# Expert outputs returned to the tokens in pairs, and expert weights stored in runs of 8 KB

**Profile.** The page is one execution under the profiler, slowest core; times in us unless marked ns, Lnnn a source line. Parts: engine busy times, 40 slices in busy tenths (PEclk is TensorE's granted clock), DMA queues, the critical chain, the costliest instruction groups (busy, mean ns, idle before and its releaser), DMA issues.

```text
span 2688.8 us, 68645 instructions
## 1 busy us (share of the span) xinstructions
PE 2450.0 (91%) x30207; PEld 2033.0 (76%) x30226; DVE 1909.9 (71%) x2306; ACT 1577.9 (59%) x2106; POOL 367.3 (14%) x180
## 2 busy tenths in 40 slices
PE   6999998999999999999999999988989889898988
PEld 5866766878867777776667787677888888888877
DVE  5676664345455566667654364499999999999997
ACT  5454344243453344535452334588888888888886
POOL 0000001000000000000020000024322423334231
PEclk9999999999999999999999999999999999999999
DMA  6511221233546454211211334489999999999996
GB/s 210 161 49 50 69 74 25 64 110 102 170 152 210 142 165 120 81 50 49 79 41 49 117 110 135 151 306 390 384 384 388 389 387 385 386 382 391 385 389 224
DMA packets 304056, 531.43 MB, mean 198 GB/s; under 512 B 18544, under 2 KB 145776, under 8 KB 303376
## 3 DMA queue, kind: packets, MB, share of 16 engines
q1 hardware_dynamic: 303616, 525.99, 55.5%
q10 hardware_dynamic: 144, 1.05, 0.1%
HBM read 524.91 MB, written 2.10 MB: 196 GB/s over the span
## 4 chain that ended last, share of the span: by engine, by line
PE 50%; DVE 35%; ACT 7%; issue 6%; DMA 1%; POOLq 0%; ACTq 0%; POOL 0%; DVEq 0%; SPq 0%
DVE arena L3054 24%; PE bank L905 10%; PE bank L751 5%; PE bank L1422 4%; PE bank L1375 4%; PE bank L781 3%; PE bank L1438 2%; DVE yacc L3062 2%; PE bank L873 2%; PE bank L690 2%; PE bank L863 2%; PE bank L925 2%; PE bank L785 1%; PE bank L793 1%; PE bank L1526 1%
## 5 line engine op out<-in xcount | busy, mean ns | idle before, releaser
L3054 DVE TENSOR_TENSOR arena<-ring,arena 128x2048 bf16<-128x2048 f32 x334 | 828.9, 2525 | 1.6 <-ACT arena L2241 1.5
L2241 ACT ACTIVATE arena<-ring 128x2048 bf16<-128x2048 f32 x334 | 636.6, 1911 | 96.4 <-PE bank L1526 27.1
L1526 PE MATMUL bank<-arena 128*128 128x0 bf16 x10752 | 490.8, 209 | 97.2 <-DVE arena L3054 91.7
L1526 PEld LDWEIGHTS bank<-arena 128*128 128x128 bf16 x10752 | 478.1, 99 | 110.6 <-DVE arena L3054 100.3
L1676 POOL TENSOR_TENSOR arena<-yacc,arena 128x512 bf16<-128x512 f32 x112 | 307.9, 2759 | 946.8 <-ACT arena L2264 946.7
L905 PE MATMUL bank<-feat,ring 128*128 128x256 f32 x1408 | 365.1, 396 | 21.0 <-ACT arena L1738 16.9
L905 PEld LDWEIGHTS bank<-feat,ring 128*128 128x128 f32 x1408 | 254.2, 192 | 81.4 <-issue 26.1
L1543 PEld LDWEIGHTS bank<-arena 128*128 128x128 bf16 x5376 | 237.8, 98 | 22.3 <-issue 21.2
L1543 PE MATMUL bank<-arena 128*128 128x0 bf16 x5376 | 244.9, 206 | 7.1 <-issue 3.9
L1745 ACT ACTIVATE arena<-bank 128x256 f32<-128x256 f32 (+1 forms) x164 | 72.3, 441 | 211.2 <-PE bank L751 85.5
L1653 POOL TENSOR_TENSOR arena<-arena 64x512 f32<-64x512 f32 x16 | 22.4, 1401 | 1011.8 <-ACT arena L1885 859.4
(11 more groups left out here) (409 smaller groups left out, 3969.2 us busy)
## 6 DMA issues: line engine op xcount, KB each, us to landing
ring<-in_moe_w_gate SPq DMA_DIRECT2D x112, 1024.0 KB, 8.3
ring<-in_moe_w_up SPq DMA_DIRECT2D x112, 1024.0 KB, 7.9
ring<-in_moe_w_down SPq DMA_DIRECT2D x112, 1024.0 KB, 8.3
ring<-in_w_in SPq DMA_DIRECT2D x76, 1024.0 KB, 5.2
ring<-in_xa_w_kv SPq DMA_DIRECT2D x16, 1024.0 KB, 5.7
ring<-in_ffn_w_gate SPq DMA_DIRECT2D x11, 1024.0 KB, 6.0
ring<-in_ffn_w_up SPq DMA_DIRECT2D x11, 1024.0 KB, 5.9
ring<-in_ffn_w_down SPq DMA_DIRECT2D x11, 1024.0 KB, 6.6
```

Source lines behind the costliest of these rows:

```text
L1526: m = mm(o, w[k // 4][wi][:, k % 4, col:col + P], xg[:, e % 2, xi, k, :].shape_from_register(width[e % 2]), start=i == 0 and k == 0, stop= ...
L2241: sc.activation(w_parts[b][0], ring[:, b * FFN_SLOT:(b + 1) * FFN_SLOT], ACT.Copy).then_inc(S["w_hi"], 1)
L3054: v.tensor_tensor(w_parts[b][1], ring[:, b * FFN_SLOT:(b + 1) * FFN_SLOT], w_parts[b][0], ALU.subtract).then_inc(S["w_lo"], 1)
```

**Starting point.**

| what | value |
|---|---|
| median of 3 runs | 2696.84 us (2689.96 to 2696.93) |
| profiled execution: time, span | 2690.97 us, 2688.8 us |
| busy over the whole span: TensorE, VectorE, ScalarE, GpSimd | 91%, 71%, 59%, 14% |
| HBM read | 524.91 MB |
| low parts of expert weights, VectorE (L3054) | 334 of 2525 ns |
| scatter products, TensorE (L1573), 1850 to 2650 us | 112, 55.1 us busy |
| additions of a scatter round, VectorE (L3069), 1850 to 2650 us | 28 of 676 ns |

**Computes.**

```python
def swiglu(h, w_gate, w_up, w_down):
    return (jax.nn.silu(h @ w_gate) * (h @ w_up)) @ w_down

def moe_swiglu(h, router, w_gate, w_up, w_down):
    logits = (h @ router).astype(jnp.float32)
    top_val, top_idx = lax.top_k(logits, TOP_K)            # TOP_K = 2
    top_p = jax.nn.softmax(top_val, axis=-1)
    gates = jnp.einsum('btk,btke->bte', top_p, jax.nn.one_hot(top_idx, N_EXPERTS, dtype=jnp.float32))
    out = jnp.zeros(h.shape, jnp.float32)
    for e in range(N_EXPERTS):                             # 8 experts, hidden width 3584
        out = out + gates[..., e:e + 1] * swiglu(h, w_gate[e], w_up[e], w_down[e])
    return out.astype(h.dtype)
...
        if l % 2 == 0:
            x = x + swiglu(h, ffn_w_gate[i], ffn_w_up[i], ffn_w_down[i])
        else:
            x = x + moe_swiglu(h, moe_router[i], moe_w_gate[i], moe_w_up[i], moe_w_down[i])
    return rms_norm(x, final_norm)
```

**Change tried.** Experts 1 and 2, 3 and 4, 5 and 6 return to the tokens together: while the second of a pair is not done, the first one's turned output and slot matrix are kept (`yb` and `GT` have two buffers each), and the four scatter rounds then accumulate both experts' products in the bank, eight matmuls in place of four, with one addition to `xt`. Experts 0 and 7 stay alone. There are 20 rounds in place of 32, with the same products. The second `yb` takes the tile `memf`, so the final norm's gain moves to a free part of the ring's tensor. Apart from that, the weights of the experts lie in HBM in the order of the chunks, so that each partition of a 1 MB load reads one run of 8 KB, where gate and up had runs of 2 KB and down of 4 KB.

```diff
@@ -333,6 +333,9 @@
         yT = view(arena, NORM_AT, KT, T)
         yb = feat[:, :, :].rearrange("p a b -> p (a b)").rearrange("p (a d) -> p a d", a=TT)
         mk, rm = area(TT, NE), area(TT, NE)
+        spare = FFN_BUFS * FFN_SLOT
+        GT, yb = [GT, view(ring, spare, TT, T)], [yb, memf[:, :, :].rearrange("p a b -> p (a b)").rearrange("p (a d) -> p a d", a=TT)]
+        fn_w = ring[:, spare + TT * T:spare + TT * T + D]
         cnt, widths = area(NE), area(NE).bitcast(mybir.dt.int32)
 
         def C(name, a=0, b=None):
@@ -479,18 +482,16 @@
                 yield [(0, (w // P, D), rows(d[f:f + w]), 0, P)]
 
 
-        def moe_chunks(n, e):
-
-            f = n % STEPS * FE_STEP
+        def moe_chunks(n):
+
             for w in (me_g, me_u):
                 for h in range(2):
-                    yield view_of((4, FE_STEP)), rows(w[0, e])[:, 4 * h:4 * h + 4, f:f + FE_STEP]
-
-        def down_chunks(n, e):
-
-            f = n % STEPS * FE_STEP
+                    yield w[2 * n + h]
+
+        def down_chunks(n):
+
             for h in range(2):
-                yield view_of((2, D)), rows(me_d[0, e, f + 256 * h:f + 256 * h + 256])
+                yield me_d[2 * n + h]
 
         def used(n, phase):
 
@@ -510,6 +511,10 @@
         SIDE = {(1, 0): ("y", 0), (1, 1): ("y", 1), (1, 2): ("y", 2), (2, 0): ("y", 3), (2, 1): ("w", 0),
                 (2, 2): ("s", 0), (3, 0): ("s", 1), (3, 1): ("s", 2), (3, 2): ("s", 3)}
         SIDE.update({(4 + i // 3, i % 3): ("g", i) for i in range(8)})
+
+        def set_of(e):
+
+            return [i for i in range(NE) if (i + 1) // 2 == (e + 1) // 2]
 
         def side_round(n, point):
 
@@ -517,12 +522,9 @@
             kind, r = SIDE.get((f, point), (None, 0))
             if kind == "g":
                 return (kind, e + 1, r) if e < NE - 1 else (None, 0, 0)
-            if kind is not None and e:
+            if kind is not None and e and (kind != "s" or set_of(e - 1)[-1] == e - 1):
                 return kind, e - 1, r
             return None, 0, 0
-
-        def view_of(shape):
-            return lambda b: view(ring, b * FFN_SLOT, *shape)
 
         class Stream:
             def __init__(self):
@@ -655,20 +657,20 @@
 
             def load_moe(chunks):
 
-                for dst, src in chunks:
+                for src in chunks:
                     b = ring_free(1, base)
-                    sp.dma_start(dst(b), src).then_inc(S[f"slot{b}"], 16)
+                    sp.dma_start(slot_ap(b), src).then_inc(S[f"slot{b}"], 16)
 
             for n in range(NE * STEPS):
-                load_moe(moe_chunks(n, n // STEPS))
+                load_moe(moe_chunks(n))
                 if n == 0:
 
                     sp.wait_ge(S["x_new"], 20)
-                    sp.dma_start(memf[:, 0:4, :].rearrange("p a b -> p (a b)"),
+                    sp.dma_start(fn_w,
                                  final_norm.partition_broadcast(P)).then_inc(S["par_dma"], 16)
                 else:
-                    load_moe(down_chunks(n - 1, (n - 1) // STEPS))
-            load_moe(down_chunks(NE * STEPS - 1, NE - 1))
+                    load_moe(down_chunks(n - 1))
+            load_moe(down_chunks(NE * STEPS - 1))
 
             for t in range(TT):
                 sp.wait_ge(S["norm_x0"], 1 + 3 * LAYERS + t + 1)
@@ -1569,8 +1571,10 @@
                     t, h = r // 2, r % 2
                     pe.wait_ge(S["mo_yb"], 4 * e + made)
                     pe.wait_ge(S["mo_GT"], e + 1)
-                    for s in range(TT):
-                        m = mm(bk(o), GT[:, s, t * P:(t + 1) * P], yb[:, s, h * 512:(h + 1) * 512], start=s == 0, stop=s == 1)
+                    parts = [(i, s) for i in set_of(e) for s in range(TT)]
+                    for i, s in parts:
+                        m = mm(bk(o), GT[i % 2][:, s, t * P:(t + 1) * P], yb[i % 2][:, s, h * 512:(h + 1) * 512],
+                               start=(i, s) == parts[0], stop=(i, s) == parts[-1])
                     m.then_inc(S["mo_sc"], 1)
 
                 def side(n, point):
@@ -1588,7 +1592,7 @@
                         busy[0] = "mo_GT", e + 1
                     if kind == "s":
                         scatter(e, r, 7)
-                        busy[0] = "mo_x", 4 * e + r + 1
+                        busy[0] = "mo_x", 4 * ((e + 1) // 2) + r + 1
                     if kind == "g":
                         pe.wait_ge(S["mo_A"], e + 1)
                         gather(e, r, 7)
@@ -1710,7 +1714,7 @@
             def norm_last(src):
 
                 for t in range(TT):
-                    act.wait_ge(S["mo_x"], 4 * (NE - 1) + 2 * t + 2)
+                    act.wait_ge(S["mo_x"], 4 * (NE // 2) + 2 * t + 2)
                     act.wait_ge(*c.last())
                     sc.activation(sqj, src[:, t, :], ACT.Square, accum_out=small[:, t:t + 1]).then_inc(*c.inc("norm_ss"))
                     act.wait_ge(S["norm_ms"], c.need("norm_ms"))
@@ -2277,17 +2281,17 @@
                     act.wait_ge(S["mo_tr"], 4 * e + (r if i is None else i) + 1)
                     if e and r == 0:
 
-                        act.wait_ge(S["mo_sc"], 4 * e)
+                        act.wait_ge(S["mo_sc"], 4 * ((e + 1) // 2))
                     h = r % 2
-                    sc.activation(yb[:, r // 2, h * 512:(h + 1) * 512], bk(o), ACT.Copy).then_inc(S["mo_yb"], 1)
+                    sc.activation(yb[e % 2][:, r // 2, h * 512:(h + 1) * 512], bk(o), ACT.Copy).then_inc(S["mo_yb"], 1)
 
                 def weights_of_slots(e, o=7):
 
                     act.wait_ge(S["mo_gtr"], e + 1)
                     if e:
 
-                        act.wait_ge(S["mo_sc"], 4 * e)
-                    sc.activation(GT, bk(o).rearrange("p (a b) -> p a b", a=2), ACT.Copy).then_inc(S["mo_GT"], 1)
+                        act.wait_ge(S["mo_sc"], 4 * ((e + 1) // 2))
+                    sc.activation(GT[e % 2], bk(o).rearrange("p (a b) -> p a b", a=2), ACT.Copy).then_inc(S["mo_GT"], 1)
 
                 def side(n, point):
 
@@ -2391,7 +2395,7 @@
 
                 if t == 0:
                     dve.wait_ge(S["par_dma"], 48)
-                v.tensor_tensor(yflat[:, t * D:(t + 1) * D], src[:, t, :], memf[:, 0:4, :].rearrange("p a b -> p (a b)"),
+                v.tensor_tensor(yflat[:, t * D:(t + 1) * D], src[:, t, :], fn_w,
                                 ALU.mult).then_inc(*c.inc("dve_step"))
                 dve.wait_ge(*c.last())
 
@@ -3064,7 +3068,7 @@
                 def scattered(e, r, o=7):
 
                     t, h = r // 2, r % 2
-                    dve.wait_ge(S["mo_sc"], 4 * e + r + 1)
+                    dve.wait_ge(S["mo_sc"], 4 * ((e + 1) // 2) + r + 1)
                     x_ = xt[:, t, h * 512:(h + 1) * 512]
                     v.tensor_tensor(x_, bk(o), x_, ALU.add).then_inc(S["mo_x"], 1)
 
@@ -3121,7 +3125,7 @@
                         scattered(NE - 1, 2 * t + h, 4 + 2 * t + h)
                         if t and not h:
                             scale_last(0)
-                    dve.wait_ge(S["mo_x"], 4 * (NE - 1) + 2 * t + 2)
+                    dve.wait_ge(S["mo_x"], 4 * (NE // 2) + 2 * t + 2)
                     weighed(xt, t)
                 scale_last(1)
                 y_ = yflat[:, D + D // 2:2 * D]
@@ -3206,6 +3210,10 @@
             a = a.reshape(LAYERS, 256, D)
         if n == "moe_router":
             a = a.reshape(D, NE)
+        if n in ("moe_w_gate", "moe_w_up"):
+            a = a.reshape(NE, 2, 4, P, STEPS, FE_STEP).transpose(0, 4, 1, 3, 2, 5).reshape(NE * STEPS * 2, P, SLOT)
+        if n == "moe_w_down":
+            a = a.reshape(NE, STEPS, 2, 2, P, D).transpose(0, 1, 2, 4, 3, 5).reshape(NE * STEPS * 2, P, SLOT)
         arrays[n] = a
     arrays = {f"in_{n}": np.ascontiguousarray(a) for n, a in arrays.items()}
     nc = bacc.Bacc("TRN2", target_bir_lowering=False, num_devices=1, dynamic_dma_scratch_size=1024)
```

**Estimate beforehand.** The prediction took VectorE to bound the expert stage. Waits of 20 us, less 7.2 us of additions saved and 3 us returned, gave about +10 us; with 2 us taken off for a high median, 2704 us, range 2688 to 2715.

**Outcome.** About level: a run takes 0.46% more time than it did.

| | before | after |
|---|---|---|
| median | 2695.48 us (20 runs, 2688.94 to 2702.69) | 2708.15 us (20 runs, 2698.59 to 2715.19) |
| ratio | | 1.0046, 95% interval 1.0035 to 1.0057 |
| profiled execution's span | 2688.8 us | 2711.9 us |

The change makes the kernel slower by about 12.4 us (interval 9.4 to 15.4; these are the ratio's shares of 2695.48 us). The profiled execution after, of 2714.02 us, is one of the slowest of its 20.

The account below looks back on a forecast made before the run.

Parts of the forecast that it names:

- VectorE bounds the stage: Expert stage: VectorE busy for all 100 us of each of two stretches, DMA share 1.03 to 1.04, TensorE some 12 us free.
- the 8 KB runs no gain: Expert weight loads: longer runs should shorten nothing that sets the end, so no gain was given.
- few: Expert stage: few waits end on a weight load, and none of them holds VectorE up.
- Almost no slack at the rounds: Last of four scatter rounds ends at about 2160.4, VectorE comes at 2160.56, so longer rounds make it stand still.
- The sum: Whole kernel: 20 - 7.2 - 3, about +10 us, less 2 us, giving 2704 us, slightly slower.
- the waits at 20 us for three pairs: Scatter rounds of the three pairs: VectorE, taking instructions in order, stands still, costing about 20 us in all.
- the saving at 7.2: VectorE's additions to the token tile: 12 of 32 go, 0.60 us each, saving 7.2 us, all on the path.
- a return of 3 from fewer collisions with GpSimd and shorter waits of TensorE: Expert stage: shorter GpSimd collision and smaller wait for the token addition may return 2 to 4 us; 3 in the sum.
- took off 2: Final forecast: 2 us less, as the measured median lies at the top of its three times.
- 6.5 to 7: Scatter rounds of each pair: VectorE would stand still for about 6.5 to 7 us.
- the 7.2 reckoned: TensorE's scatter rounds: four rounds take 1.79 us each, so four double rounds add 7.2 us to a step and a third.
- The other side: Expert stage: TensorE gets ahead, loads shorten, double rounds hide, 2686 us; chance of faster by over 0.3% 0.18.

**Why the prediction was right.**

**The main cause.** The change loses time because it gathers TensorE's scatter products of two experts into four rounds within about a step, where TensorE had hardly any time to spare, while VectorE, which sets the pace of the stage, waits in order for each result. VectorE stood still 5.67 us in each of the three pairs, 17.0 us in all, where it had no such wait before; the 12 additions that it was spared give back 7.2 us (12 of 0.60 us). With the pairing alone undone the kernel took 2694.21 us, as before; with the pairing kept and the first expert's four products left out of each round 2689.10 us, without a wait; with the pairing kept and its rounds set one to a step 2693.71 us, with 4.5 us of waits. With the change as it is it takes 2708.15 us, against 2695.48 before.

**VectorE bounds the stage.** The prediction gave the 8 KB runs no gain, as VectorE sets the pace: it was busy for all 100 us of stretches of 100 us, although the DMA share was over 1 in the same rows. It held. With the pairing undone, the 8 KB runs cut the weights' packets from 129,793 to 42,218 and their queue's share from 102.5% to 97.6% (1850 to 2650 us), and the kernel took 0.9990 of the time before (0.9978 to 1.0003); with the pairs, the ratio was 1.0046 in the new order and 1.0051 in the old. ScalarE did wait for loads, and more often than the prediction's "few": 49.9 us in 111 waits from 1850 to 2600 us before, and 32.8 us in 43 with the 8 KB runs and no pairs. But hardly any of it reached VectorE, which waited for ScalarE's high parts 0.2 us in the one kernel and not at all in the other. So the DMA share near 1 did not tell which engine the others wait for; the waits did.

The Trainium skill, "DMA: Bandwidth & Descriptors", section Specifications, gives 512 B as the least transfer for the line rate. The traces agree as far as they go: runs of 2 and 4 KB moved 386 GB/s between 1850 and 2650 us, and runs of 8 KB without the pairs 387.

**Almost no slack at the rounds.** Before, the last of four rounds ended at about 2160.4 us and VectorE came for it at 2160.56, without a wait in the records. From such a meeting one can tell that TensorE's next microsecond there will show, though its busy share of 87% over 100 us suggests room. It did show: the waits sit at exactly these additions, and where TensorE has its free time, in the steps without rounds, it could not work ahead for this one, as VectorE sets the pace there.

**The sum.** The prediction put the waits at 20 us for three pairs, the saving at 7.2 and a return of 3 from fewer collisions with GpSimd and shorter waits of TensorE, +10 us, and took off 2 because the median of three runs looked high: 2704 us. Mechanism and sign held. Two terms were off, and that 20 - 3 comes to the measured 17.0 us is luck.

The waits were 5.67 us in a pair, not 6.5 to 7. The four rounds hold TensorE 6.8 us longer, close to the 7.2 reckoned. But from its last wait for a low part to the end of the fourth round TensorE took 27.1 us before (2133.13 to 2160.24) and 32.8 after (2143.28 to 2176.11), 5.7 us more: about 1.1 us of gaps among the rounds of before, at waits recorded as 0.33 and 0.29 us above all, had gone.

The return from fewer collisions did not come. In the profiled executions the low parts of the weights took 3.7 us less in all, but VectorE's instructions for the slot matrix 5.1 us more, 1.4 us more together. With the two terms that were foreseen the account is 17.0 - 7.2 = 9.8 us, and with these 1.4 us it is 11.2, against a measured 12.4 (9.4 to 15.4).

**The other side did not come.** The strongest way to a faster kernel was that TensorE would get ahead in the freed steps and hide the double rounds. It did not get ahead: it waits for VectorE's low parts (80 us of such waits from 1850 to 2650 us after the change), once more just before the rounds, until 2143.28 with the first round at 2149.86, and so it starts them from no lead. Nor did the longer runs in the weight loads give time, as said above.

**What to carry to other kernels.**

Work that an off-path engine does beside a pipeline costs nothing only as long as each stretch of the order has room for it. Merging two small insertions into one saves on the engine that bounds, but doubles the insertion, and the busy share over many steps does not tell whether one step can hold it. Before merging, look at where the consumer arrives: if it meets the result within tenths of a microsecond, spread the merged pieces over more steps in the same change. Here that alone took away some 14 us of loss (1.0046 to 0.9993 of the time before), though it left no clear gain (0.9981 to 1.0006).

**What was not expected of the hardware.**

Time saved on VectorE seems to come back in part as longer VectorE instructions. Three low parts took 6.68 us while GpSimd stood still (from 2049.57 us, before the change), 2.23 us each, and 8.62 us beside two GpSimd operations (from 2059.58), 2.87 us each. VectorE is not always the one that is held up: from 2109.28 five low parts took 11.09 us, 2.22 each, while one GpSimd operation, 1.16 us at its shortest, is recorded as 11.81 us long (ends on GpSimd are rough). And the collision can move to other instructions. At one step, before and after:

```profile
2173.74 8.61 DVE L3054 TENSOR_TENSOR arena<-ring,arena 128x2048 bf16<-128x2048 f32 x3
2182.27 0.72 DVE L3077 TENSOR_SCALAR arena<-cs,arena,gates 128x256 f32<-128x256 f32 x2
...
2189.12 6.68 DVE L3058 TENSOR_TENSOR arena<-ring,arena 128x2048 bf16<-128x2048 f32 x3
2195.72 2.42 DVE L3081 TENSOR_SCALAR arena<-cs,arena,gates 128x256 f32<-128x256 f32 x2
```

GpSimd was at work beside both, by its records from 2174.51 for 5.69 us and from 2190.37 for 7.62. After the change the three low parts ran unhindered, and the two small instructions of the slot matrix (L3077, L3081 after) took 2.42 us in place of 0.72. This happened three times, once after the rounds of each pair.

So low parts and slot-matrix instructions have to be taken together, over the whole stage. They took 834.7 us before and 834.0 with every expert alone, the two kernels with 32 additions. In the four with 20 they took 836.1 (the change), 838.8 (the change with the weights in the old order), 838.4 (the first expert's products left out) and 836.3 us (one round a step). That is 1.4 to 4.8 us more, of the 7.2 saved, and it may be why leaving out the products gained 5.9 us and not 7.2. There is one profile of each kernel, so this is not shown.

The Trainium skill, "SBUF — State Buffer", section SBUF: two separate sides, says that VectorE with two SBUF inputs and a GpSimd operation that reads SBUF hold a common port in turn, each for a whole instruction. The traces agree that the two slow each other and that either can be the one held up, with 2.23 and 2.87 us on VectorE and 1.16 and 11.81 us on GpSimd; no run here took GpSimd's work away to test it.
